# Expert weights of a mixture-of-experts block: ten SBUF places side by side, and each half of a gate-up matrix loaded by one transfer of 4 MB

**Profiler page.** One profiled execution on the slowest core, in us unless ns is written; L12 is line 12 of the kernel. 1 busy time (PEld: TensorE's weight loads), 2 busy tenths in 40 slices (PEclk: granted clock), 3 DMA queues, 4 the chain that ended last, 5 costly groups with the idle time before them and its releaser, 6 DMA issues.

```text
span 1272.9 us, 12842 instructions
## 1 busy us (share of the span) xinstructions
PE 1212.0 (95%) x5176; PEld 501.0 (39%) x5176; DVE 249.8 (20%) x662; ACT 219.2 (17%) x388; POOL 3.4 (0%) x11
## 2 busy tenths in 40 slices
PE   8999999999999999999999999999999999999996
PEld 5664565544533333333333333333333333333332
DVE  1346443211231112111112111111111111111112
ACT  3130232200311111111111111111111111111102
POOL 0000000000000000000000000000000000000000
PEclk9999999999999999999999999999999999999999
DMA  9733323354789999999999999999999999999995
GB/s 365 318 128 132 133 90 142 137 231 169 281 355 425 427 427 428 428 428 428 428 428 428 428 428 428 428 428 428 428 428 428 428 429 428 428 428 428 429 428 208
DMA packets 36202, 453.42 MB, mean 356 GB/s; under 512 B 5360, under 2 KB 6000, under 8 KB 9040
## 3 DMA queue, kind: packets, MB, share of 16 engines
q1 hardware_dynamic: 32976, 449.10, 84.2%
q10 hardware_dynamic: 3056, 3.56, 0.8%
q0 software_dynamic: 144, 0.39, 0.1%
HBM read 451.99 MB, written 1.05 MB: 356 GB/s over the span
## 4 chain that ended last, share of the span: by engine, by line
PE 62%; DMA 35%; DVE 1%; issue 1%; ACT 1%; SPq 0%; ACTq 0%; DVEq 0%
DMA ring<-in_w_gate_up 19%; PE bank L1052 16%; PE bank L774 13%; PE bank L1081 12%; PE bank L762 7%; DMA late<-in_w_gate_up 7%; DMA mem_kv<-in_w_gate_up 7%; PE bank L1002 3%; PE bank L983 3%; DMA misc<-in_kv_lora_g 2%; PE bank L1011 1%; PE bank L994 1%; PE bank L756 1%; PE bank L1071 1%; DMA ring<-in_w_in 1%; PE bank L974 1%
## 5 line engine op out<-in xcount | busy, mean ns | idle before, releaser
L1052 PE MATMUL bank<-ring,mem_lt 128*64 128x512 f32 x1232 | 275.5, 594 | 22.2 <-DMA ring<-in_w_gate_up 22.2
L1052 PEld LDWEIGHTS bank<-ring,mem_lt 128*64 128x64 f32 x1232 | 86.4, 137 | 205.3 <-issue 159.7
L1477 DVE TENSOR_SCALAR early<-bank 128x512 f32<-128x512 f32 x32 | 22.1, 692 | 694.2 <-PE bank L1052 694.2
L1081 PE MATMUL bank<-ring,roped 128*64 128x512 f32 x608 | 136.9, 595 | 0.0
L774 PE MATMUL bank<-ring,late 128*128 128x512 f32 (+1 forms) x320 | 129.3, 556 | 0.0
L701 ACT ACTIVATE roped<-early 128x512 f32<-128x512 f32 x32 | 20.2, 630 | 448.6 <-DVE early L1477 448.6
L774 PEld LDWEIGHTS bank<-ring,late 128*128 128x128 f32 x320 | 59.2, 190 | 55.2 <-issue 51.7
L1081 PEld LDWEIGHTS bank<-ring,roped 128*64 128x64 f32 x608 | 41.9, 137 | 78.3 <-issue 76.0
L1002 PE MATMUL bank<-rot_b,misc 64*128 64x512 f32 x264 | 65.6, 615 | 0.7 <-ACT rot_b L711 0.7
L983 PE MATMUL bank<-mem_v,misc 128*64 128x512 f32 x256 | 60.4, 592 | 0.0
L762 PE MATMUL bank<-ring,late 128*128 128x512 f32 x128 | 56.1, 592 | 0.0
(11 more groups left out here) (194 smaller groups left out, 938.7 us busy)
## 6 DMA issues: line engine op xcount, KB each, us to landing
ring<-in_w_gate_up SPq DMA_DIRECT2D x77, 2048.0 KB, 40.2
ring<-in_w_down SPq DMA_DIRECT2D x38, 2048.0 KB, 43.1
early<-in_w_gate_up SPq DMA_DIRECT2D x13, 2048.0 KB, 40.2
queries<-in_w_gate_up SPq DMA_DIRECT2D x13, 2048.0 KB, 40.2
late<-in_w_gate_up SPq DMA_DIRECT2D x13, 2048.0 KB, 41.6
mem_kv<-in_w_gate_up SPq DMA_DIRECT2D x12, 2048.0 KB, 41.7
ring<-in_w_in SPq DMA_DIRECT2D x10, 2048.0 KB, 7.7
mem_kv<-in_w_down SPq DMA_DIRECT2D x7, 2048.0 KB, 44.6
```

Of the source, the lines that this page charges most:

```text
L1052: ins = nc.tensor.matmul((BG, BL)[n // 2][SLOTS * (n % 2):SLOTS * (n % 2 + 1), :], lhs, w[:, a + n * COLS:a + (n + 1) * COLS], start=False ...
L1081: ins = nc.tensor.matmul(BY[SLOTS * n:SLOTS * (n + 1), :], ACT_T[:, k, SLOTS * h:SLOTS * (h + 1)], w[:, a:a + COLS], start=(h == 0 and k = ...
L1477: nc.vector.tensor_scalar(GC, BG[:, :], SWIGLU_LIMIT, None, ALU.min).then_inc(clipped, 1)
```

**Starting point.**

| what | value |
|---|---|
| time, median of 3 runs | 1274.78 us (1273.91 to 1276.48) |
| profiled execution, own time | 1274.75 us |
| its span in the profile | 1272.9 us |
| TensorE (PE) matmul busy | 1212.0 us, 95% of the span |
| VectorE (DVE), ScalarE (ACT) busy | 249.8 us, 219.2 us |
| bytes over DMA | 453.42 MB, mean 356 GB/s |
| DMA from slice 13 of 40 on | 425 to 429 GB/s, to the last slice but one |
| loads of expert weights, SyncE queue | 192 of 2,048 KB |

**Reference program.**

```python
N_EXPERTS = 32; MOE_TOP_K = 4; D_MODEL = 1024; D_EXPERT = 1024
x = x + merged @ w_out[l]
hn = rms_norm(x, norm_ffn_g[l])
# per expert e, over the tokens routed to it:
h = xb @ w_gate_up[e] + b_gate_up[e]            # 1024 x 2048, 8 MB per expert
gate = jnp.minimum(h[:, :D_EXPERT], SWIGLU_LIMIT)
lin = jnp.clip(h[:, D_EXPERT:], -SWIGLU_LIMIT, SWIGLU_LIMIT)
glu = gate * jax.nn.sigmoid(SWIGLU_ALPHA * gate)
y = ((lin + 1.0) * glu) @ w_down[e] + b_down[e]  # 1024 x 1024, 4 MB per expert
...
return rms_norm(x, norm_final_g)
```

**Patch.** The ten places become slices of one SBUF tensor, `places`, in the order in which they are loaded, behind 640 columns that hold the part of `early` that is longer than a place; GC, a scratch tile of the SwiGLU, moves to those columns. The first ten loads stay as they were. From expert 2 on (and for the rest of expert 1, which is only w_down), loads j and j+1 of gate-up, j = 0 and 2, become one DMA of 4 MB (`both_loads`): each partition gets one contiguous run of 32 KB where it got two of 16 KB. SyncE waits for what frees the second of the two places and then issues the one DMA. Only the semaphore of the first place is signalled, so that TensorE starts the first 16 matmuls of a pair when all 4 MB have landed. The loads of w_down stay single. Bytes, matmuls, their order and the order of the loads don't change.

```diff
-        ring = [sb(f"ring{s}", RINGW) for s in range(RING)]
+        GLU = 512 + P
+        places = sb("places", GLU + PLACES * RINGW)
+        home = {s: GLU + n * RINGW for n, s in enumerate(ORDER)}
+        ring = [places[:, home[s]:home[s] + RINGW] for s in range(RING)]
         cst = sb("cst", CONST_W)
-        late = sb("late", KD * SEQ + T * D_MODEL)
+        late = places[:, home[LATE]:home[LATE] + KD * SEQ + T * D_MODEL]
...
-        queries = sb("queries", 4096)
+        queries = places[:, home[QUERIES]:home[QUERIES] + 4096]
...
-        early = sb("early", 2048 + 7 * 3 * P)
+        early = places[:, home[EARLY] - GLU:home[EARLY] + RINGW]
...
-        mem_kv = sb("mem_kv", 4096)
+        mem_kv = places[:, home[GATES]:home[GATES] + 4096]
...
-        GC = early[:, 4096:4608]
+        GC = early[:, 0:512]
...
-        place = [r[:, :] for r in ring] + [early[:, 0:RINGW], mem_kv[:, :], queries[:, :], late[:, :]]
+        place = [places[:, home[s]:home[s] + RINGW] for s in range(PLACES)]
...
+        def signals(n):
+
+
+            return n < PLACES or n % LOADS >= GU_LOADS or n % 2 == 0
+
         def loads_landed(m, r, j):
 
             n = LOADS * r + j
-            s = ORDER[n % PLACES]
+            s, span = ORDER[n % PLACES], LOADS * PERIOD
             before = loaded[s] if s < RING else 0
-            return s, before + 16 * (n // PLACES + 1) + 16 * (LOADS * PERIOD // PLACES) * m
+            so_far = sum(signals(o) for o in range(n % PLACES, n + 1, PLACES))
+            again = sum(signals(o) for o in range(span + n % PLACES, 2 * span, PLACES))
+            return s, before + 16 * so_far + 16 * again * m
...
+            def both_loads(r, j, e):
+
+                s = ORDER[(LOADS * r + j) % PLACES]
+                src = gu_v[e, j // 2, :, :, :].rearrange("e p k n -> p (e k) n")
+                sp.dma_start(places[:, home[s]:home[s] + 2 * RINGW].rearrange("p (k n) -> p k n", k=4), src)\
+                    .then_inc(place_loaded[s], 16)
...
             def item(i, r, e, first=0):
 
-                for j in range(first, LOADS):
-                    back, before = divmod(j - PLACES, LOADS)
+                for j in list(range(first, GU_LOADS, 2)) + list(range(GU_LOADS, LOADS)):
+                    two = j < GU_LOADS
+                    back, before = divmod(j + two - PLACES, LOADS)
                     sp.wait_ge(USED[before], i + (back + 1))
-                    item_load(r, j, e)
+                    (both_loads if two else item_load)(r, j, e)
```

**Forecast.** The prediction took the DMA engines to bound the experts and summed 1274.8 - 5 (packets) + 4 (start gap) + 3.7 (end) = 1277.5 us, range 1272.5 to 1282.5; faster 0.15, within 0.2% 0.35, slower 0.50.

**After the run.** The kernel needs nearly the same time, 0.22% more.

| what | before | after |
|---|---|---|
| time, median | 1274.47 us (18 runs) | 1277.38 us (18 runs) |
| ratio after / before | | 1.0022, 95% interval 1.0013 to 1.0032 |
| profiled execution: its time, its span | 1274.75, 1272.9 us | 1275.84, 1274.0 us |
| first matmul of expert 0, in the trace | 356.84 us | 356.12 us |
| start of the matmuls behind the last gate-up landing | 1246.56 us | 1244.30 us |

The change makes the kernel slower by 0.22%, about 2.9 us by the medians. The last gate-up weights are in SBUF 2.3 us earlier than before in these two traces (0.7 us of it because the experts start earlier), yet the end is later.

What follows compares the result with a forecast made beforehand.

Steps and rivals of the forecast that it cites:

- The bound: Experts from 370 to 1240 us: DMA engines set the pace at 428 GB/s without a gap, 29.4 us per expert.
- Fewer packets: Expert weight loads: eighteen fewer packets per engine save 0.16 to 0.18 us per expert, over 30 experts about 5 us.
- the share of the other queue: Source of the packet cost: its 3056 packets averaged 1,165 B and 53 ns, giving an estimated 10 ns fixed cost each.
- The gap at the start: Expert 2's paired loads wait for later uses, 370.8 and 384.0: DMA gaps of 0.6 and 3.3 us, about 4 us lost.
- the restart: DMA queue run dry at the start: a restart of about 1.5 us, counted in the gaps.
- the first gap: Expert 2's first pair, waiting until 370.8 instead of 367: a DMA gap of 0.6 us.
- The end: Expert 31's last gate-up landing: 32 matmuls follow instead of 16, adding 3.7 us.
- A faster kernel: Packet cost nearer 18 ns or stream nearer peak saves 10 us or more, smaller start gap: 1270 us; faster given 0.15.
- rows cut into 16 KB packets all the same: Paired loads: the 32 KB rows are split into 16 KB packets anyway, time about 1282 us; no chance of its own.

**Why the time was forecast rightly, and where its terms were off.**

**The outcome.** One transfer of 4 MB with 32 KB rows in place of two of 2 MB made the kernel 0.22% slower, 1274.47 to 1277.38 us. The main cause is the coarser unit at the two ends of the DMA-bound stage: by the traces it costs 2.6 us at the start, where the DMA engines run dry, and 3.4 us at the end, where 32 matmuls and not 16 follow the last landing, and fewer packets give back 4.2 us. With the gate-up loads of expert 2 and of the last half of expert 31 put back to 2 MB, and 57 pairs kept at 4 MB, the kernel took 1272.66 us, 0.9992 of before (0.9980 to 1.0003): the loss is gone, and a gain over before is not shown.

**The bound.** The forecast took the DMA engines as what sets the pace of the experts. Right: in the kernel before, landings of the last gate-up load follow each other by 29.37 us, and the DMA engines have no idle share (1.01 from 390 to 1240 us).

**Fewer packets, forecast -5 us; measured -4.2 us.** The forecast had 54 packets per expert and engine fall to 36, each with some 10 ns of fixed cost. The packets fell from 25578 to 17012 in 870 us, and the expert from 29.37 to 29.22 us, so 0.15 us / 18 = 8.3 ns a packet. With the waits and places of the change but each pair loaded by two DMAs with 16 KB rows, the expert took 29.36 us and the kernel 1280.75 us; between first expert and last landing it took 4.2 us more than the changed kernel. No run separates larger rows from half as many DMAs, so that each packet carries the fixed cost is argued and not shown. The saving held, the size was a fifth too large: the share of the other queue that it came from is rounded to a tenth of a per cent on the page, which leaves 7 to 14 ns (the forecast said 7 to 13), and the measured 8.3 lies within. The Trainium skill, "DMA: Bandwidth & Descriptors", section "Bandwidth", "Measured", puts the floor of a 64-packet transfer at about 10.5 ns a packet; that is a whole short packet on another kind of queue, and this case's 8.3 ns are an estimate of the part of a long packet's time that doesn't grow with its bytes; for this stage the measurement decides.

**The gap at the start, forecast +4 us; measured +2.4 to +2.6 us, and 1.4 to 2.0 us where it was closed.** The step was that SyncE must wait for expert 0's w_down to be used before it can issue the second pair of expert 2, while the queue has run dry. The DMA share falls to 0.73 and 0.79 in two 5 us windows, 380 to 390 us, which makes 2.4 us; with 16 KB rows and the same waits, the stretch from the first expert to the last landing is 2.6 us longer than before. With expert 2's loads separate the share is 0.99, that stretch 2.0 us shorter than in the changed kernel and the time 1275.03 us; with the last half-expert separate too, the first expert to the landing for expert 30 is 1.4 us shorter. The term that was mis-sized is the restart: the forecast had added 1.5 us from issue to moving data to each of two gaps, 0.6 and 3.3 us. The trace shows 0.9 us from the issue at 383.3 to its first packets at 384.2, and the engines idle 2.4 us there; the first gap hardly exists (the share from 350 to 380 us is 0.86 against 0.87). That the DMA-bound stage doesn't give the gap back was right.

**The end, forecast +3.7 us; measured +3.4 us.** The last landing is followed by 32 matmuls (7.11 us) and not 16 (3.68 us); from that landing to the end it is 29.7 us and was 26.3. The forecast had added a second 3.68 us; the second 16 took 3.43.

**The alternatives.** A faster kernel, 1270 us, asked for 18 ns a packet or a stream nearer its peak. Measured were 8.3 ns and 430 GB/s against 428. The other one, rows cut into 16 KB packets all the same and about 1282 us, didn't come about: the packets fell by a third. Its price was about right, as the kernel that loads its pairs with 16 KB rows took 1280.75 us.

**What stays open.** The terms of the traces add up to +1.8 us (2.6 + 3.4 - 4.2), as they must: they are parts of the distances from the first expert to the end of the span, 917.9 and 916.1 us. How the 1.8 us divide between the start and the packets is sure to some 0.6 us only, as closing the same gap was worth 2.0 us in one kernel and 1.4 us in another. The medians differ by 2.9 us, with an interval of 1.7 to 4.1. The 1.8 lie at its lower edge; the rest may be chance, an attention part that starts the experts later, or executions whose last 32 gate-up matmuls ran on the lower clock, 8.78 us in place of 7.09. No run separates these. So a part of the match of forecast and median is luck: the forecast's terms added up to 2.7 us, 0.9 more than the traces', from a gap set 1.4 us too long and an end 0.3 us too long, less 0.8 us too much for the packets, and that is about what the traces leave unexplained.

**What to carry to other kernels.**

In a stage bound by one DMA queue, a larger transfer is paid for at its two ends, where the queue isn't full yet and where the last landing has work behind it: keep the first refills and the last load small, and make only those between large. Here that took the loss away; whether it gains anything over small transfers throughout is within the noise. Count the gain beforehand as packets saved times the fixed cost of one, read from two queues of the same page with different packet sizes; here it was 0.5% of the stage, small enough for two losses of about 3 us to eat it. When the last wait is taken out, look for the wait before it: putting back only the last half-expert gave about 2 of 3.4 us by the traces, as TensorE was then the one that was behind.

**What the runs showed of the hardware.**

TensorE's granted clock fell to its lower level after some waits of 2.04 to 2.21 us, though TensorE had worked for some 27 us since its last wait for weights. One such place in the changed kernel, in windows of TensorE (busy us, PEclk, DMA share, GB/s):

```profile
1185.00:1186.00 1.00, 0.12 (x2) 1.00 0.96 410
1186.00:1187.00 1.00, 1.00 (x4) 0.50 0.88 377
1187.00:1188.00 1.00, 1.00 (x4) 0.50 1.15 492
1188.00:1189.00 1.00, 1.00 (x4) 0.50 1.01 426
1189.00:1190.00 1.00, 1.00 (x6) 0.79 0.92 393
1190.00:1191.00 1.00, 1.00 (x6) 1.00 1.08 459
```

0.50 is 1.2 GHz and 1.00 is 2.4 GHz; the Trainium skill, "TensorE: Matmul & The Clock Gate", "Part 1: The HAM clock gate", gives these two levels, and the windows agree, 0.79 being one that holds both. The group takes 8.78 us in place of 7.09. Of the kernel before, with two waits of 0.75 and 1.25 us per expert where the changed one has a single wait, no group is slow, and its mean clock is 0.998 against 0.987. In the changed kernel 8 of the 21 groups behind a wait from 660 us on are slow. In the middle of the run the lower clock costs nothing: the next wait for a landing shrinks from 2.05 to 0.36 us, which is why slow and full groups mostly alternate, and landings stay 29.22 us apart. In the last expert no wait is left to take up the loss: with expert 2's loads separate, the last group took 8.78 us and the part after the last landing 31.4 us, not 29.7. In three executions of the changed kernel the last group ran at the full clock, although the wait before it was 2.04 to 2.07 us, so the length of the wait alone doesn't decide it.
